# First input projection of a two-block kernel: from normalised input to raw input times the norm's weight, scaled when tiles leave PSUM

## The chip, the cores and the metric

The kernel runs on one core of a Trainium2 chip. A core has five engines that run their own instruction lists side by side: TensorE (PE; its weight loads are shown as PEld), VectorE (DVE), ScalarE (ACT), GpSimd (POOL) and SyncE (SP), which here issues the transfers. They wait for each other through semaphores. The metric is device time in microseconds (us) of one execution; lower is better. Times of a kernel are the median of several executions.

## What is computed

The reference runs two transformer blocks one after the other on one sequence of 1024 tokens with 1024 features, all in float32. Only the beginning of the first block, and the first product of the second block's modulation, bear on the change:

```python
def rmsnorm(x, g):
    y = xf * lax.rsqrt(jnp.mean(xf * xf, axis=-1, keepdims=True) + EPS) * g
h = rmsnorm(x, attn_pre_norm[l])
proj = h @ w_in[l]                       # queries, keys, values of three attentions
# second block, much later:
mod = jax.nn.silu(c) @ w_ada[l] + b_ada[l]
```

The inverse root in `rmsnorm` is one number per token. It can be multiplied into `x` ahead of the product, or into the rows of `proj` behind it; both give the same `proj` up to rounding.

## The kernel before

Every large product is done in three passes for precision: each operand is split into a high part (rounded to a shorter format by a copy) and a low part (the operand minus its high part), and TensorE adds high·high, high·low and low·high in one PSUM bank. So an operand costs one copy (on ACT) and one subtraction (on DVE or POOL) before TensorE can use it. The input `xT` lies with features on the 128 partitions in eight slices k = 0..7 of 128 x 1024 tokens, and comes in four transfers of 1 MB. PSUM has eight banks of 128 x 512.

The stage around the change is the first 250 us. In the order of each engine's list:

SP (L495 to L533) issues the small parameters, `xT` in four parts with the store of a bias line between them (L503 to L507), the value weights `wv` (1.5 MB, L509), the bias line back in turned order (`mflip`, L511), then the modulation weights: eight parts `adaA[k]` of 1 MB (L512 to L523), and the weights of the input projection `w_in` into two slots (L530). The slots and some `adaA` parts share memory, so some of these wait for TensorE (`s_au` counts the parts it has used).

ACT squares the eight slices (`squares(0)`, L1371), DVE adds the squares up (`sums(0)`, L1950). TensorE turns the sum into a mean per token (`mean(0)`, L682: 16 records of matmuls with one column, in bank 6), ACT takes the root (L1378), DVE the inverse and puts it on a diagonal (L1962, L1963), TensorE spreads it over all partitions (`spread(0)`, L689), and ACT copies that to SBUF (L1382). Then DVE multiplies `xT` by the norm's weight and the inverse root (L2006), ACT makes the high part `n_hi` (L1430), DVE the low part `n_lo` (L2011), in sixteen pieces of 128 x 512. POOL makes the low part of the value weights in one instruction (L2611).

TensorE's list: ten matmuls that only keep its clock up (`keep_clock(10)`, L791), `mean(0)`, two of four matmuls that turn the bias (L788), `spread(0)`, the other two, four steps of the modulation (L770, each four float32 matmuls of 512 columns, shown as eight records), the value projection (L803 to L815), four more steps of the modulation, and then thirteen tiles of the input projection (L818 to L838). The value projection has four tiles t with two halves h, eight units of eight slices k with three matmuls of 384 columns. An input tile has two halves of eight slices with three matmuls of 512 columns, 48 in all.

Around the input tiles, ACT makes the high part of the weights for tile n (`first_high`, L1399) when tile n-2 is through, POOL the low part (`first_low`, L2607). Each tile's left half leaves PSUM through DVE (L1994, L2026), its right half through ACT (L1414, L1451). A tile may start when the tile two before it has left PSUM. Two more norms are worked in: for the second, ACT squares tiles 0 and 1 behind tile 2, DVE adds the two squares in its list behind its own half of tile 3 (`sums(1)`, L2040, one addition L1950 and a tiny copy L1956), and TensorE does `mean(1)` directly behind tile 3 (L835, L836) and `spread(1)` behind tile 4:

```python
if t in (3, 5):
    mean(1 if t == 3 else 2)      # PE, L836; waits for the sum of squares from DVE
...
if t == 3:                        # DVE, L2039, behind its evacuation of tile 3
    sums(1)
    diagonal(1)
```

Behind the last tile TensorE waits for both halves of tile 12 and goes on with the rotation of a key (`swapped`, L843).

Of the kernel before, what the change touches and what calls it, by code (L numbers as in the profile page):

```python
# [15 lines left out]
P = 128  # L16
# [40 lines left out]
def bass_two_blocks(nc, T):  # L57
# [3 lines left out]
    with ExitStack() as ctx:  # L61
# [65 lines left out]
        mflip = view3(128, SWA_H, 256)  # L127
# [35 lines left out]
        adaA = [view(kb, 2 * D) for kb in (16, 24, 0, 8, 156, 184, 176, 192)]  # L163
# [108 lines left out]
        s_h = sem("normalised")  # L272
# [47 lines left out]
        s_n1 = sem("first_input_normalised")  # L320
# [58 lines left out]
        FIRST_ADA = [1] * KT  # L379

# [113 lines left out]
        def _(sp):  # L494
# [7 lines left out]
            sp.dma_start(extm, T["extmask"]).then_inc(par, 16)  # L502
            for i in range(4):  # L503
                if i == 2:
                    sp.wait_ge(s_bls, 1)
                    sp.dma_start(ext_d.ap(), exts).then_inc(s_bld, 16)
                sp.dma_start(xT[:, 2 * i:2 * i + 2, :], T["xT"][:, 2 * i:2 * i + 2, :]).then_inc(xl[i], 16)  # L507
            ada = T["w_ada_2"].rearrange("l (k p) n -> (l k) p n", p=P)
            sp.dma_start(wv, T["w_in_v"]).then_inc(extra, 16)  # L509
            sp.wait_ge(s_bld, 16)  # L510
            sp.dma_start(mflip, bass.AP(ext_d, 0, [[1, P], [384, 8], [1, 256]])).then_inc(s_bias, 16)  # L511
            for k in (0, 1, 2, 3, 4, 7):  # L512
                sp.dma_start(adaA[k], ada[k, :, 0:2 * D]).then_inc(s_al[k], 16)
            sp.wait_ge(s_bc, 1)
# [3 lines left out]
            for i in range(7):  # L518
                if i < 2:
                    sp.wait_ge(s_au, 3 + i)  # L520
                if i == 2:
                    sp.wait_ge(s_h, KT)
                    sp.dma_start(adaA[5], ada[5, :, 0:2 * D]).then_inc(s_al[5], 16)  # L523
# [147 lines left out]
        def _(pe):  # L671
# [108 lines left out]
            def modulations(ks):  # L780

                for k in ks:
                    modulation(k, adaA[k], (s_al[k], 16), 4, 4).then_inc(s_au if k < KT - 1 else s_ad, 1)
# [7 lines left out]
            keep_clock(10)  # L791
            mean(0)
            pe.wait_ge(s_bias, 16)
            bias_turned(range(2))
            spread(0)
            bias_turned(range(2, 4)).then_inc(s_flip, 1)
# [3 lines left out]
            modulations(range(4))  # L800
            pe.wait_ge(extra, 16)
            pe.wait_ge(s_ilo, 1)
            for t in range(4):  # L803
                if t == 0:
                    pe.wait_ge(s_n1, KT + 1)
                if t == 2:
                    pe.wait_ge(s_h, KT)
                for h in range(2):
                    tile_free(T_V + t, h)
                    out, rows = ps[:, 2 * (t % 2) + h, 0:384], slice((2 * t + h) * P, (2 * t + h + 1) * P)  # L810
                    for k in range(KT):
                        pe.matmul(out, n_hi[:, k, rows], v_hi[:, k, :], start=(k == 0), stop=False)
                        pe.matmul(out, n_hi[:, k, rows], v_lo[:, k, :], start=False, stop=False)
                        m = pe.matmul(out, n_lo[k][:, rows], v_hi[:, k, :], start=False, stop=(k == KT - 1))
                    m.then_inc(tps, 1)  # L815
            modulations(range(4, KT))

# [538 lines left out]
        def _(act_e):  # L1356
# [35 lines left out]
            squares(0, lambda k: xT[:, k, :], lambda k: [(xl[k // 2], 16)])  # L1392
# [10 lines left out]
            act_e.wait_ge(extra, 16)  # L1403
            act_e.activation(v_hi[:, 0:KT // 2], wv[:, 0:KT // 2], ACT.Copy)
            root(0)
            act_e.activation(v_hi[:, KT // 2:KT], wv[:, KT // 2:KT], ACT.Copy).then_inc(s_ihi, 1)
            spread(0)
            act_e.wait_ge(s_flip, 2)
            act_e.activation(swab.rearrange("p a b -> p (a b)"), banks(0, 2048), ACT.Copy)

            def half1(t, out, scale=None):

                act_e.wait_ge(tps, 2 * t + 2)
                return act_e.activation(out[0], out[1], ACT.Copy, scale=scale) if scale else act_e.activation(out[0], out[1], ACT.Copy)  # L1414
# [5 lines left out]
            def v_tile(t):  # L1420

                g = T_V + t
                half1(g, (swav[:, 2 * t + 1, :], ps[:, b1(g), 0:P]))
                act_e.activation(VH[:, 2 * t + 1, 0:256], ps[:, b1(g), P:384], ACT.Copy).then_inc(eva, 1)

            for half in range(2):
                for k in range(KT):
                    part = slice(half * HALF, (half + 1) * HALF)
                    act_e.wait_ge(s_n1, half * KT + k + 1)
                    act_e.activation(n_hi[:, k, part], xT[:, k, part], ACT.Copy).then_inc(s_nhi, 1)  # L1430
                    if half and k == 6:
                        v_tile(0)
            v_tile(1)
            for n in range(2):
                first_high(n)
            for t in range(2, 4):
                v_tile(t)
# [3 lines left out]
            for t in range(13):  # L1441
                g = T_IN + t
                src = ps[:, b1(g), :]
                if t < 2:
                    half1(g, (cq[:, t, hi], src)).then_inc(eva, 1)
                elif t == 2:
                    half1(g, (ckv[:, hi], src)).then_inc(eva, 1)
                elif t < 7:
                    dst, h = (QH, 2 * (t - 3)) if t < 5 else (KH, 2 * (t - 5))
                    half1(g, (dst[0:HD, h, hi], src[0:HD]), HD ** -0.5 if t < 5 else None)  # L1450
                    act_e.activation(dst[0:HD, h + 1, hi], src[HD:P], ACT.Copy, scale=HD ** -0.5 if t < 5 else 1.0).then_inc(eva, 1)  # L1451
                elif t == 7:
                    half1(g, (swak[:, hi], src)).then_inc(eva, 1)
                elif t < 12:
                    act_e.wait_ge(s_h, KT + 2 + 1)
                    half1(g, (swaq[:, t - 8, hi], src), HD ** -0.5).then_inc(eva, 1)
                else:
                    half1(g, (krope[64:96, hi], src[64:96]))
                    act_e.activation(flog[0:4, hi], src[0:4], ACT.Identity, bias=fbias[0:4]).then_inc(eva, 1)
# [477 lines left out]
        def _(v):  # L1937
# [47 lines left out]
            sums(0)  # L1985
            rs = inverse(0)
# [9 lines left out]
            def v_tile(t):  # L1996

                g = T_V + t
                half0(g, swav[:, 2 * t, :], ps[:, b0(g), 0:P])
                v.tensor_copy(VH[:, 2 * t, 0:256], ps[:, b0(g), P:384]).then_inc(evv, 1)  # L2000

            for half in range(2):
                part = slice(half * HALF, (half + 1) * HALF)
                for i in range(KT + 1):
                    if i < KT:
                        v.scalar_tensor_tensor(xT[:, i, part], xT[:, i, part], col("attn_pre", i), rs[:, part], ALU.mult, ALU.mult).then_inc(s_n1, 1)  # L2006
                    if half and i == 6:
                        v_tile(0)
                    if i:
                        v.wait_ge(s_nhi, half * KT + i)  # L2010
                        m = v.tensor_tensor(n_lo[i - 1][:, part], xT[:, i - 1, part], n_hi[:, i - 1, part].bitcast(F32), ALU.subtract)  # L2011
                        if half:
                            m.then_inc(s_h, 1)
            for t in range(1, 4):
                v_tile(t)
            for t in range(13):
                g = T_IN + t
                src = ps[:, b0(g), :]
                if t < 2:
                    half0(g, cq[:, t, lo], src).then_inc(evv, 1)  # L2020
                elif t == 2:
                    half0(g, ckv[:, lo], src).then_inc(evv, 1)
                elif t < 7:
                    dst, h = (QH, 2 * (t - 3)) if t < 5 else (KH, 2 * (t - 5))
                    half0(g, dst[0:HD, h, lo], src[0:HD], HD ** -0.5 if t < 5 else None)
                    v.tensor_scalar(dst[0:HD, h + 1, lo], src[HD:P], HD ** -0.5 if t < 5 else 1.0, None, ALU.mult).then_inc(evv, 1)  # L2026
                elif t == 7:
                    half0(g, swak[:, lo], src).then_inc(evv, 1)
                elif t < 12:
# [855 lines left out]
```

## Time and profile before

| | us |
|---|---|
| median of 3 executions | 2589.52 |
| lowest, highest | 2587.97, 2590.65 |
| the profiled execution, its own time | 2590.66 |
| its span in the trace | 2588.8 |
| TensorE busy, share of the span | 2452.7 (95%) |
| VectorE busy | 1610.7 (62%) |
| ScalarE busy | 1254.0 (48%) |
| GpSimd busy | 689.7 (27%) |
| TensorE's clock in the 40 slices of the span | nearly always at full speed |

A page of the profile gives busy time by engine, slices of the span, the transfer queues, the chain of work that ended last, and the costliest groups of instructions; the trace behind it is asked for the same by stretch, engine or line. The profiled execution lasted 1.86 us longer than its span, and 1.14 us longer than the median. A name such as L836 is a line of the kernel. A busy time of a matmul is longer than the distance to the next one, since they overlap.

### The profile page before, as it was taken

To read this page: it belongs to the slowest core of one execution; us is meant where nothing else is said; L and a number is where in the kernel's file an instruction comes from. 1 tells how busy PE (TensorE), PEld (TensorE's weight loads), DVE (VectorE), ACT (ScalarE), POOL (GpSimd) and SP (SyncE) were. 2 spreads that over 40 slices of the span, in tenths; PEclk is the share of its full clock that TensorE was granted. 3 is DMA by queue.
4 is the path that set the end of the run, shared out by engine and by line. 5 is a ranking of instruction groups with operands and counts; after the bars stand their busy time and mean duration, and the time that the engine had idled before them with its cause. 6 is when DMAs were issued, how large, how long until landed. Compare 5 with 4: busy or idle time off the path is not lost.

```text
span 2588.8 us, 32543 instructions
## 1 busy us (share of the span) xinstructions
PE 2452.7 (95%) x11378; PEld 1918.5 (74%) x11378; DVE 1610.7 (62%) x2439; ACT 1254.0 (48%) x1852; POOL 689.7 (27%) x396
## 2 busy tenths in 40 slices
PE   8999899999999999999999999999997999999996
PEld 5787567777778788777778777765764888888884
DVE  5032887756643367665432635588247999999997
ACT  4121554434543323343433421376344888888886
POOL 1222100113434477334456222121220110111100
PEclk9999999999999999999999999999998999999997
DMA  7100000022222264222223111000138999999996
GB/s 279 49 33 17 34 1 1 1 114 82 82 82 97 97 230 146 80 82 84 95 98 114 66 65 49 33 1 1 67 117 316 402 387 386 397 386 390 396 361 219
DMA packets 86601, 384.06 MB, mean 148 GB/s; under 512 B 7980, under 2 KB 9180, under 8 KB 71520
## 3 DMA queue, kind: packets, MB, share of 16 engines
q1 hardware_dynamic: 81744, 365.25, 37.5%
q0 software_dynamic: 4752, 17.43, 2.5%
q8 instruction: 63, 1.03, 0.2%
q14 instruction: 42, 0.34, 0.0%
HBM read 361.60 MB, written 21.05 MB: 148 GB/s over the span
## 4 chain that ended last, share of the span: by engine, by line
PE 72%; issue 11%; DVE 8%; POOL 4%; ACT 4%; DMA 1%; POOLq 0%; SPq 0%; DVEq 0%; ACTq 0%
PE ps L947 10%; PE ps L949 10%; PE ps L948 10%; PE ps L1299 7%; PE ps L1301 7%; PE ps L1300 7%; POOL w_lo L2667 4%; PE ps L756 3%; PE ps L902 2%; PE ps L826 2%; PE ps L828 2%; PE ps L827 2%; PE ps L748 2%; PE ps L1149 1%; PE ps L770 1%
## 5 line engine op out<-in xcount | busy, mean ns | idle before, releaser
L2667 POOL TENSOR_TENSOR w_lo<-arena,w_hi 128x1024 fp32r<-128x1024 f32 x188 | 462.7, 2462 | 746.4 <-ACT w_hi L1544 742.2
L2543 DVE TENSOR_TENSOR e_lo<-arena,e_hi 128x1024 fp32r<-128x1024 f32 x384 | 454.2, 1221 | 45.4 <-ACT e_hi L1875 34.1
L1875 ACT ACTIVATE e_hi<-arena 128x1024 fp32r<-128x1024 f32 x384 | 404.1, 1062 | 103.1 <-PE ps L1301 103.1
L1544 ACT ACTIVATE w_hi<-arena 128x1024 fp32r<-128x1024 f32 x188 | 198.4, 1055 | 362.9 <-PE ps L949 362.9
L947 PE MATMUL ps<-h_hi,w_hi 128*128 128x512 f32 x848 | 342.6, 404 | 21.4 <-POOL w_lo L2667 11.7
L948 PE MATMUL ps<-h_lo,w_hi 128*128 128x512 f32 x848 | 335.9, 396 | 0.0
L949 PE MATMUL ps<-h_hi,w_lo 128*128 128x512 f32 x848 | 335.9, 396 | 0.0
L947 PEld LDWEIGHTS ps<-h_hi,w_hi 128*128 128x128 f32 x848 | 162.9, 192 | 66.1 <-issue 28.1
L1299 PE MATMUL ps<-e_hi,x_hi 128*128 128x512 f32 x512 | 202.2, 395 | 3.0 <-DVE x_lo L2538 2.6
L1301 PE MATMUL ps<-e_lo,x_hi 128*128 128x512 f32 x512 | 199.5, 390 | 0.0
L1300 PE MATMUL ps<-e_hi,x_lo 128*128 128x512 f32 x512 | 199.3, 389 | 0.0
L949 PEld LDWEIGHTS ps<-h_hi,w_lo 128*128 128x128 f32 x848 | 162.6, 192 | 35.3
L948 PEld LDWEIGHTS ps<-h_lo,w_hi 128*128 128x128 f32 x848 | 163.3, 193 | 33.6 <-issue 1.2
L2234 DVE SCALAR_TENSOR_TENSOR arena<-ps,cols,arena 128x511 f32<-128x511 f32 x88 | 63.8, 746 | 198.0 <-ACT arena L1631 198.0
L947 PE MATMUL ps<-a_hi,w_hi 128*128 128x512 f32 x352 | 138.0, 392 | 3.5 <-DVE arena L2248 3.5
L948 PE MATMUL ps<-act_lo,w_hi 128*128 (+1 forms) x352 | 137.6, 391 | 0.0
L949 PE MATMUL ps<-a_hi,w_lo 128*128 128x512 f32 x352 | 137.6, 391 | 0.0
L1950 DVE TENSOR_TENSOR arena<-arena 128x512 f32<-128x512 f32 (+2 forms) x85 | 85.7, 1008 | 72.7 <-ACT arena L1371 68.6
L1631 ACT ACTIVATE arena<-ps,cols 128x512 f32<-128x512 f32 x88 | 63.6, 773 | 136.5 <-PE ps L949 135.7
L2781 POOL DMA_INDIRECT residual_rows<-arena,tiny x15 | 27.3, 1821 | 356.7 <-DVE arena L2550 356.7
L1299 PEld LDWEIGHTS ps<-e_hi,x_hi 128*128 128x128 f32 x512 | 96.2, 188 | 22.4 <-DVE x_lo L2538 2.9
L1301 PEld LDWEIGHTS ps<-e_lo,x_hi 128*128 128x128 f32 x512 | 96.1, 188 | 20.3
(372 smaller groups left out, 5094.4 us busy)
## 6 DMA issues: line engine op xcount, KB each, us to landing
arena<-in_w_up SPq DMA_DIRECT2D x108, 1024.0 KB, 7.0
arena<-in_w_down SPq DMA_DIRECT2D x86, 1024.0 KB, 7.2
arena<-in_w_gate SPq DMA_DIRECT2D x64, 1024.0 KB, 9.4
arena<-in_w_in SPq DMA_DIRECT2D x18, 1024.0 KB, 4.8
arena<-in_w_out SPq DMA_DIRECT2D x16, 1024.0 KB, 4.7
arena<-in_w_ada SPq DMA_DIRECT2D x12, 1024.0 KB, 12.1
arena<-in_w_ada SPq DMA_DIRECT2D x24, 512.0 KB, 6.8
routed_rows<-arena SPq DMA_DIRECT2D x8, 520.0 KB, 2.6
```

The lines of the kernel that those rows point to most:

```text
L756: i = pe.matmul(ps[:, value_bank(w, isdense(w)), 0:HD], probsT[w % 2][:, j * P:(j + 1) * P], group(w)[2](w % 8, j), start=(j == 0), stop=( ...
L947: pe.matmul(out, w_hi[:, q, w], hi, start=start, stop=False)
L948: pe.matmul(out, w_hi[:, q, w], lo, start=False, stop=False)
L949: return pe.matmul(out, w_lo[:, q, w], hi, start=False, stop=stop)
L1299: pe.matmul(out, hi[:, k, :], e_hi[:, r, w], start=(k == 0), stop=False)
L1300: pe.matmul(out, lo[:, k, :], e_hi[:, r, w], start=False, stop=False)
L1301: m = pe.matmul(out, hi[:, k, :], e_lo[:, r, w], start=False, stop=(k == KT - 1))
L1544: act_e.activation(w_hi[:, q, :], slot[c][:, q * D:(q + 1) * D], ACT.Copy).then_inc(s_whi, 1)
L1875: act_e.activation(e_hi[:, (2 * sl + a) % RING, :], slot[sl][:, a * D:(a + 1) * D], ACT.Copy).then_inc(s_ehi, 1)
L1950: v.tensor_tensor(sm[:, 0:n], sm[:, 0:n], sqs[k % 2][:, 0:n], ALU.add).then_inc(s_add, 1)
L2543: v.tensor_tensor(e_lo[:, r, :], slot[sl][:, a * D:(a + 1) * D], e_hi[:, r, :].bitcast(F32), ALU.subtract).then_inc(s_elo, 1)
L2667: gp.tensor_tensor(w_lo[:, q, :], slot[c][:, q * D:(q + 1) * D], w_hi[:, q, :].bitcast(F32), ALU.subtract).then_inc(s_wlo, 1)
```

## The change

The value and input projections take the raw input times the norm's weight. ACT makes `n_hi` from `xT` in one step per slice, between the squares, and DVE makes `n_lo` in one step per slice, between the additions. For slices 4 to 7 the low part is written over the slice itself, so it waits for the slice's square. The inverse root is multiplied in when tiles leave PSUM: for values it is one number per partition, for the thirteen input tiles it is a row `rs0` of 1024 tokens, and DVE does both halves of these tiles. The value weights are loaded ahead of the input, their low part is made half by DVE, half by POOL. TensorE does the first two value tiles (four units) slice by slice as the parts become ready, then the other two unit by unit, with `mean(0)` and `spread(0)` between their matmuls, and then all eight steps of the modulation with the bias turned between them. The modulation parts and the turned bias get other places and other waits in the transfer list.

The diff, cut to its core:

```diff
 # SP
+            sp.dma_start(wv, T["w_in_v"]).then_inc(extra, 16)
             for i in range(4):
                 sp.dma_start(xT[:, 2 * i:2 * i + 2, :], T["xT"][:, 2 * i:2 * i + 2, :]).then_inc(xl[i], 16)
+            sp.wait_ge(s_bls, 1)
+            sp.dma_start(ext_d.ap(), exts).then_inc(s_bld, 16)
+            for k in range(4):
+                sp.dma_start(adaA[k], ada[k, :, 0:2 * D]).then_inc(s_al[k], 16)
...
             for i in range(7):
                 if i < 2:
-                    sp.wait_ge(s_au, 3 + i)
+                    sp.wait_ge(s_au, 5)
 # TensorE
-            keep_clock(10)
-            mean(0)
...
+            keep_clock(6)
+            pe.wait_ge(s_n1, 2)
+            for k in range(KT):
+                if k == KT // 2:
+                    pe.wait_ge(s_ilo, 1)
+                pe.wait_ge(s_nhi, k + 1)
+                for u in range(4):
+                    value_product(u // 2, u % 2, k, False)
+                pe.wait_ge(s_h, k + 1)
+                for u in range(4):
+                    m = value_product(u // 2, u % 2, k, True)
...
+            for t in range(2, 4):
+                for h in range(2):
+                    if t == 3:
+                        pe.wait_ge(eva if h else evv, 1)
+                    for k in range(KT):
+                        if (t, h, k) == (2, 1, 2):
+                            mean(0)
+                        if (t, h, k) == (3, 0, 4):
+                            spread(0)
+                        value_product(t, h, k, False)
+                        m = value_product(t, h, k, True)
...
+            modulations(range(2))
+            pe.wait_ge(s_bias, 16)
+            bias_turned(range(2, 4))
+            modulations(range(2, 4))
+            bias_turned(range(2)).then_inc(s_flip, 1)
             modulations(range(4, KT))
 # ACT
+            act_e.activation(v_hi[:, 0:KT // 2], wv[:, 0:KT // 2], ACT.Copy).then_inc(s_n1, 1)
+            act_e.activation(v_hi[:, KT // 2:KT], wv[:, KT // 2:KT], ACT.Copy).then_inc(s_ihi, 1)
+            def first_input_high(k):
+                act_e.wait_ge(xl[k // 2], 16)
+                act_e.activation(n_hi[:, k, :], xT[:, k, :], ACT.Copy, scale=col("attn_pre", k)).then_inc(s_nhi, 1)
+            squares(0, lambda k: xT[:, k, :], lambda k: None, {k: (lambda k=k: first_input_high(k)) for k in range(KT)})
...
             for t in range(13):
...
                 if t + 2 < 13:
                     first_high(t + 2)
 # DVE
+            def first_input_low(ks):
+                for k in ks:
+                    if k < 4:
+                        v.wait_ge(s_nhi, k + 1)
+                    else:
+                        v.wait_ge(s_sq, k + 1)
+                    v.scalar_tensor_tensor(n_lo[k], xT[:, k, :], col("attn_pre", k), n_hi[:, k, :].bitcast(F32), ALU.mult, ALU.subtract).then_inc(s_h, 1)
+            sums(0, {1: lambda: first_input_low(range(3))} | {i: (lambda i=i: first_input_low((i + 1,))) for i in range(2, KT - 1)})
...
+                def scaled(dst, r, scale=1.0):
+                    if scale == 1.0:
+                        return v.tensor_tensor(dst, ps[r, out, :], rs0[r, hs], ALU.mult)
+                    return v.scalar_tensor_tensor(dst, ps[r, out, :], scale, rs0[r, hs], ALU.mult, ALU.mult)
...
+                elif t < 7:
+                    scaled(dst[0:HD, n, hs], slice(0, HD), scale)
+                    scaled(dst[0:HD, n + 1, hs], slice(HD, P), scale).then_inc(done, 1)
...
+                else:
+                    vc_.link(scaled(flog[0:4, hs], slice(0, 4)))
+                    v.tensor_scalar(flog[0:4, hs], flog[0:4, hs], fbias[0:4], None, ALU.add)
+                    scaled(krope[64:96, hs], slice(64, 96)).then_inc(done, 1)
             for t in range(13):
+                for h in range(2):
+                    first_tile(t, h)
...
                 if t == 3:
                     sums(1)
                     diagonal(1)
 # POOL
-            gp.wait_ge(s_dg, 1)
             gp.wait_ge(s_ihi, 1)
-            gp.tensor_tensor(v_lo[:], wv, v_hi[:].bitcast(F32), ALU.subtract)
+            gp.tensor_tensor(v_lo[:, KT // 2:KT], wv[:, KT // 2:KT], v_hi[:, KT // 2:KT].bitcast(F32), ALU.subtract)
```

## Rows read from the trace of the kernel before

**Rows 1.** Chain that ended last, first 250 us: start us, us, engine tile line.

```profile
21.95 3.57 PE ps L682 x16
...
33.63 13.82 PE ps L770 x32
47.46 0.37 PE ps L812
80.97 13.82 PE ps L770 x32
94.79 0.43 PE ps L826
...
138.54 1.68 PE ps L682 x16
...
152.34 1.98 PE ps L689 x16
...
245.34 0.59 ACT arena L1414
...
246.67 1.99 PE ps L843 x4
```

**Rows 2.** ACT in order of time: start us, us, instruction, idle before and its releaser.

```profile
9.15 2.00 ACT L1371 ACTIVATE arena<-arena 128x1024 f32<-128x1024 f32 x2 [0.98 <-DMA arena<-in_xT]
...
15.34 2.00 ACT L1371 ACTIVATE arena<-arena 128x1024 f32<-128x1024 f32 x2 [1.71 <-DMA arena<-in_xT]
17.80 1.06 ACT L1371 ACTIVATE arena<-arena 128x1024 f32<-128x1024 f32 x1 [0.45 <-DMA arena<-in_xT]
...
21.55 1.47 ACT L1404 ACTIVATE v_hi<-arena 128x1536 fp32r<-128x1536 f32 x1
...
138.58 0.59 ACT L1414 ACTIVATE arena<-ps 64x512 f32<-64x512 f32 x1 [7.44 <-PE ps L828]
...
139.68 1.04 ACT L1399 ACTIVATE w_hi<-arena 128x1024 fp32r<-128x1024 f32 x1
```

**Rows 3.** DVE in order of time, its first norm and around tile 3.

```profile
26.10 1.22 DVE L1963 SCALAR_TENSOR_TENSOR arena<-tiny,const 128x1024 f32<-128x1024 f32 x1
...
133.83 0.69 DVE L2026 TENSOR_SCALAR arena<-ps 64x512 f32<-64x512 f32 x1
134.45 1.21 DVE L1950 TENSOR_TENSOR arena<-arena 128x1024 f32<-128x1024 f32 x1
135.76 0.15 DVE L1956 COPY tiny<-tiny 128x1 f32<-128x1 f32 x1
...
141.28 2.99 DVE L1963 SCALAR_TENSOR_TENSOR arena<-tiny,const 128x1024 f32<-128x1024 f32 x1
```

**Rows 4.** POOL in order of time, value weights and the weights of tile 5.

```profile
27.41 6.67 POOL L2611 TENSOR_TENSOR v_lo<-arena,v_hi 128x3072 fp32r<-128x3072 f32 x1 [26.96 <-DVE arena L1963]
...
140.80 2.40 POOL L2607 TENSOR_TENSOR w_lo<-arena,w_hi 128x1024 fp32r<-128x1024 f32 x1 [9.07 <-ACT w_hi L1399]
```

**Rows 5.** Costliest groups and transfers on the page: busy us, mean ns; KB, us to landing.

```profile
L2234 DVE SCALAR_TENSOR_TENSOR arena<-ps,cols,arena 128x511 f32<-128x511 f32 x88 | 63.8, 746 | 198.0 <-ACT arena L1631 198.0
...
arena<-in_w_in SPq DMA_DIRECT2D x18, 1024.0 KB, 4.8
```

**Rows 6.** Stretches: us, busy of PE, PEld, DVE, ACT, POOL, granted clock, DMA share, GB/s.

```profile
17.00:21.00 4.00, 0.68 (x2) 0.00 (x0) 3.69 (x4) 3.31 (x4) 0.00 (x0) 0.98 0.97 401
21.00:31.00 10.00, 9.05 (x30) 6.98 (x31) 2.22 (x4) 3.65 (x5) 3.59 (x1) 0.50 1.03 408
558.00:562.00 4.00, 1.70 (x8) 1.05 (x7) 1.05 (x2) 3.16 (x5) 3.23 (x2) 1.00 0.00 0
```

**Rows 7.** PE in order of time behind a wait in a later stage.

```profile
641.06 0.50 PE L947 MATMUL ps<-m_swa,w_hi 128*128 128x512 f32 x1 [1.86 <-POOL w_lo L2667]
...
642.10 0.63 PE L948 MATMUL ps<-m_swa,w_hi 128*128 128x512 f32 x1
...
645.51 0.40 PE L947 MATMUL ps<-m_dense,w_hi 128*128 128x512 f32 x1
```

More of the change, by code:

```diff
@@ L799, in _ @@
             pe.wait_ge(s_rs, 1)
[L800 to L815, printed above, removed]
+            pe.wait_ge(evv, 3)
+            pe.wait_ge(eva, 3)
+            modulations(range(2))
+            pe.wait_ge(s_bias, 16)
+            bias_turned(range(2, 4))
+            modulations(range(2, 4))
+            pe.wait_ge(evv, 4)
+            pe.wait_ge(eva, 4)
+            bias_turned(range(2)).then_inc(s_flip, 1)
             modulations(range(4, KT))
+            pe.wait_ge(s_n1, 3)
             for t in range(13):
@@ L1402, in _ @@
             act_e.activation(apad[:, 0:1], epst, ACT.Sqrt)
-            act_e.wait_ge(extra, 16)
-            act_e.activation(v_hi[:, 0:KT // 2], wv[:, 0:KT // 2], ACT.Copy)
             root(0)
[L1406 to L1409, printed above, removed]
             def half1(t, out, scale=None):
                 act_e.wait_ge(tps, 2 * t + 2)
-                return act_e.activation(out[0], out[1], ACT.Copy, scale=scale) if scale else act_e.activation(out[0], out[1], ACT.Copy)
+                return act_e.activation(out[0], out[1], ACT.Copy, scale=scale) if scale is not None else act_e.activation(out[0], out[1], ACT.Copy)
             def b1(t):
@@ L1422, in v_tile @@
                 g = T_V + t
[L1423 to L1432, printed above, removed]
-            v_tile(1)
+                at, scale = VALUE_BANK[t] + 1, rms[0][:, 2 * t + 1:2 * t + 2]
+                half1(g, (swav[:, 2 * t + 1, :], ps[:, at, 0:P]), scale)
+                act_e.activation(VH[:, 2 * t + 1, 0:256], ps[:, at, P:384], ACT.Copy, scale=scale).then_inc(eva, 1)
+            act_e.wait_ge(s_dg, 1)
+            v_tile(0)
+            v_tile(1)
+            spread(0)
+            for t in range(2, 4):
+                v_tile(t)
+            act_e.wait_ge(s_flip, 2)
+            act_e.activation(swab.rearrange("p a b -> p (a b)"), banks(0, 2048), ACT.Copy).then_inc(s_n1, 1)
             for n in range(2):
                 first_high(n)
-            for t in range(2, 4):
-                v_tile(t)
             act_e.wait_ge(s_ad, 1)
@@ L1441, in _ @@
             for t in range(13):
[L1442 to L1459, printed above, removed]
                 if t + 2 < 13:
@@ L1998, in v_tile @@
                 g = T_V + t
[L1999 to L2013, printed above, removed]
@@ L2014, in _ @@
-            for t in range(1, 4):
-                v_tile(t)
-            for t in range(13):
[L2017 to L2029, printed above, removed]
+                at, scale = VALUE_BANK[t], rms[0][:, 2 * t:2 * t + 1]
@@ L2619, in _ @@
             gp.wait_ge(s_h, 8)
+            gp.wait_ge(s_flip, 2)
             gp.memset(KH[64:96, 0:4, :], 0.0).then_inc(s_aug, 1)
```

71 lines of the change are left out of this document (46 added, 25 removed).

## The prediction, made before the change was run

> **What bounds the kernel now.** I read the page's engine shares first: TensorE is busy for 95% of the span, so what counts is when TensorE waits or runs at a lower clock. The chain of waits over the first 250 us [rows 1] shows the stage of the change as one TensorE line: the mean at 21.95, four modulation steps at 33.63, the value projection at 47.46, four more steps at 80.97, the first input tile at 94.79, then tiles without a gap. The tile loop has 48 matmuls a tile: tiles 0 to 3 take 138.54 - 94.79 = 43.75 us for 192 matmuls, 0.228 us each; the value projection takes 80.97 - 47.46 = 33.5 us for 192, 0.1745 each. So before 94.79 time is lost in two ways: TensorE has nothing useful until about 22 us, and it then runs at the lower clock. The stretches [rows 6] show both: 0.68 us of work in 17 to 21, then a granted clock of 0.50 (1.2 instead of 2.4 GHz) in 21 to 31. The change is worth what it moves the first tile ahead, less what it puts in the way behind.
>
> **The first stage after the change.** It is a chain through ACT and DVE, worked out slice by slice.
>
> Loads: input parts are taken up at 9.15, 15.34 and 17.80, the last two 2.46 us apart for 1 MB [rows 2]. The value weights (1.5 MB, 3.7 us) now go first, so they land near 10.4 and the four parts of the input at 12.9, 15.3, 17.8, 20.2. ACT makes two halves of v_hi at 1.47 [rows 2]: done at 13.4. Then each slice is a high part and a square, 1.0 each (2.00 for two [rows 2]). No part of the input is late for this.
>
> POOL makes half the value weights' low part, half of 6.67 us [rows 4], from 13.5 to 17.0. A DVE step that falls beside such a POOL step is held up: the diagonal took 1.22 us alone at 26.10 and 2.99 at 141.28 [rows 3], where POOL worked from 140.80 to 143.20 [rows 4] and DVE ended 1.07 us later. So the first low part on DVE (due at 14.5) ends at 18.1, the next two at 19.3 and 20.5 (1.22 each, as the undisturbed diagonal), the first addition (1.21 [rows 3]) at 21.7.
>
> From then on the lists lock each other. Square k waits for addition k-2 of the list, the low part of slice k >= 4 waits for square k, and the next addition stands behind that low part on DVE. One slice costs 1.06 + 1.22 + 1.21 and about 0.1 for passing on, 3.6 us. Square 3 can start at 21.8, square 4 at 24.1 (behind one more low part and addition), squares 5, 6 and 7 at 27.7, 31.3 and 34.9, and the last low part ends at 37.3. TensorE needs 12 matmuls a slice, 2.1 us, so it keeps up and ends its last four at 38.0. The sum of squares is ready at 39.9, when TensorE is in the next unit.
>
> Then come 96 matmuls (16.75), the mean (1.68) and the spread (1.98 [rows 1]): 58.4. The eight modulation steps are 2 x 13.82 [rows 1], and four bias matmuls, of the same kind as the 32 records of a group of four steps, 8 records of 0.43: 31.1 in all. The first tile starts at 89.5 instead of 94.79: **5.2 us gained**. Its weights: the transfer goes out with the fifth modulation step, 10.4 us before the tile starts, and takes 4.8 [rows 5], then a copy (1.04 [rows 2]) and POOL's 2.40 [rows 4]: 2.1 us to spare, so it costs nothing; if the transfer took twice as long it would cost 2.7. The memsets and steps that POOL is moved past lie beside TensorE's tiles.
>
> The bounds: if POOL's step does not hold up DVE here, the chain is 0.8 us shorter, and with DVE steps back to back at 1.1 another 1 us: 7 gained. If every hand-over costs 0.3 more, over five slices, 3.5 gained. The scale on value tiles needs the diagonal before unit seven, about half a microsecond ahead of it; being late costs at most 1.5. Together 2.5 to 7.
>
> **Tile 3.** This is the step that I price highest against the change. Before, DVE evacuated only the left half of tile 3, while TensorE was still on the right half: two pieces at 133.83 and behind, the addition of the two squares at 134.45, the copy that reports the sum at 135.76 [rows 3]. The mean followed tile 3 at 138.54 [rows 1] without a wait. Now both halves stand before the addition in DVE's list, and the right half can only leave when TensorE has ended it. So TensorE, which does the mean directly behind tile 3, waits for two scaled evacuations (0.75 each by the nearest row of that form, 746 ns [rows 5]), the addition and the copy. Without anything else that is 1.5 + 1.2 + 0.25 = 2.9 us. But ACT no longer evacuates, so where its weight copy for tile 5 began at 139.68, behind evacuations from 138.58 [rows 2], it now starts at once and POOL's 2.40 us step [rows 4] runs from 1.1 to 3.5 us behind the tile. The addition, due at 1.5, falls beside it and ends 1.07 behind it, at 4.6; with the copy **4.9 us** of waiting. I take this, since the diagonal at 141.28 is the same meeting of the same engines at the same place.
>
> The clock is the second part of this price. The wait is longer than the gap before 21.95, which lowered the clock [rows 6], and much longer than the 1.86 us ahead of 641.06 [rows 7], behind which eight matmuls from 642.10 to 645.51 took 0.426 each instead of 0.228: 1.6 us lost. And what follows the wait is the mean, 16 records of one column, which took 3.57 us at the lower clock and 1.68 at the higher [rows 1]: 1.9 more. Tile 4 then runs slow for a time; rows 7 price that at 1.6, the first stage (clock low from the end of the mean at 25.5 until 31) at about 2.8. I take 2.0: **3.9 us**, with bounds 0 (the clock holds, as it did with 1.70 us of work in 558 to 562 [rows 6]) and 4.7. The mean behind tile 5 has a whole tile for its sum and keeps its place.
>
> **The last tile.** TensorE goes on when both halves have left PSUM: 245.34 to 246.67 [rows 1], two ACT steps beside which DVE was idle. Now DVE does three in a row (0.75, about 0.5 and 0.7), 2.0 instead of 1.35: **0.65 us**, bounds 0.2 and 1.2. ACT's table load, which stood behind its evacuation, is hidden either way by DVE's next step. The other evacuations on DVE (0.75 to 1.5 a half) lie beside 5.5 us of matmuls.
>
> **The sum.** -5.2 + 4.9 + 3.9 + 0.65 = +4.25 us against the profiled execution's 2590.66: 2594.9. That execution is 1.14 above the median; against the median 2589.52 the forecast is **2593.8**. A measurement of this kernel can tell about 0.2% (5.2 us) from no change: the forecast lies within it, on the slow side. The bounds of the terms taken singly give -7 + 2.9 + 0 + 0.2 = -3.9 and -2.5 + 4.9 + 4.7 + 1.2 = +8.3.
>
> **Rivals.**
>
> *The stall is small.* Either POOL's step does not meet the addition, or the clock holds. Then tile 3 costs 2.9 with a shorter fall of the clock (2.4), or 4.9 alone. For it: 558 to 562 kept its clock through a poor stretch [rows 6]. Against it: 141.28 [rows 3]. Sum -5.2 + 5.1 + 0.65, about +0.5: 2590.
>
> *Slower: the value stage starves TensorE of its clock.* From slice 5 on TensorE works 2.1 of every 3.6 us, in thin bursts. If its clock falls there, 12 matmuls take 4.2 us, more than the chain's 3.6, so TensorE becomes the bound for three slices (1.8), its last four matmuls take 0.7 more, and the next unit starts slow as in rows 7 (1.6): +4.1, sum +8.3, **2597.9**, slower than before. It decides in the place between 28 and 40 us: a granted clock of 0.50 there that lasts into the next unit. For it: rows 7, where a gap of 1.86 was enough. Against it: gaps here are 1.5 us each, and 558 to 562, with less work than here, kept 1.00 [rows 6]. The Trainium skill, page "TensorE: Matmul & The Clock Gate", section "HAM oscillation — how this bites in real kernels", tells of a loop that waited before every K tile and lost its clock at each one, and advises doing all K tiles of one output tile in one go. By that rule this rival is what happens, since the change turns the first two value tiles from the one order into the other; the trace so far agrees only in part, with one gap that cost the clock (1.86 us [rows 7]) and one poor stretch that did not [rows 6].
>
> *Faster: no wait behind tile 3.* If TensorE meets the sum in time after all, or the wait is covered by something that I overlook, only the gain and the last tile stay: -4.5, 2585; with the short first stage -6.4, 2583. Against it: the order of the two lists.
>
> *The change doesn't do what it says* would show as a first tile at 94 or later, for instance if the input's parts come later behind the value weights than 12.9 to 20.2: then tile 3 and the last tile are pure loss, +9.5, 2599. The load rates of rows 2 speak against it.
>
> **Chances.** Forecast 0.48, small stall 0.23, starved clock 0.19, no wait 0.07, late first tile 0.03. Of the forecast's own spread (2590 to 2597) some 0.17 lies above 2594.7, with the two slow rivals 0.38 slower. Of the no-wait case 0.04, with a long tail of the gains, lies below 2584.3: I say 0.06 faster. 0.56 is left for within 0.2%. The range, 2586 to 2599, leaves out most of the no-wait case and the ends of the slow ones.
>
> **What will show it.** In the changed profile: the first tile starts at 88 to 91; squares 4 to 7 come 3.6 us apart with low part and addition between; TensorE's mean behind tile 3 shows 3 to 5 us of idle time released by DVE's tiny copy, and a granted clock of 0.50 for some microseconds behind it; the key's rotation starts 2 us behind tile 12. The prediction fails if the mean behind tile 3 starts without a wait, if the clock between 14 and 58 us is low, or if the first tile starts outside 87 to 93.

## The result and the profile after

The changed kernel takes 2598.97 us (median of 6 runs, 2594.61 to 2603.22) against 2590.09 (2587.79 to 2593.95) for the kernel before on the same chip: a ratio of 1.0032, 95% interval 1.0018 to 1.0046, or 8.3 us slower (4.7 to 11.9). The forecast was 2593.8, 4.25 us slower. The profiled execution lasted 2598.81, with a span of 2597.0.

The first stage, in the chain that ended last of the changed kernel (start us, us, engine, tile, line), to be read against [rows 1]:

```profile
14.37 6.16 DVE n_lo L2006 x3
20.53 1.15 DVE arena L1961
...
31.12 1.07 ACT arena L1398
32.25 1.17 issue
33.42 1.23 DVE arena L1961
34.67 1.07 ACT arena L1398
35.77 1.29 DVE n_lo L2006
...
58.31 6.96 PE ps L774 x16
...
89.89 0.43 PE ps L853
```

It is the chain of low part, addition and square that was forecast: squares every 3.55 us, the first tile at 89.89 instead of 94.79. The three low parts at 14.37 take 6.16 instead of about 3.8, since POOL worked from 13.38 to 17.05 beside them:

```profile
13.38 3.67 POOL L2639 TENSOR_TENSOR v_lo<-arena,v_hi 128x1536 fp32r<-128x1536 f32 x1 [12.93 <-ACT v_hi L1421]
```

Around tile 3 three engines' lists in order of time (start us, us, instruction, idle before and its releaser) are to be read against [rows 3, 4] and the mean of [rows 1]. DVE:

```profile
133.69 1.39 DVE L2038 SCALAR_TENSOR_TENSOR arena<-ps,arena 64x512 f32<-64x512 f32 x2 [4.05 <-PE ps L855]
135.11 3.19 DVE L1961 TENSOR_TENSOR arena<-arena 128x1024 f32<-128x1024 f32 x1
138.41 0.15 DVE L1967 COPY tiny<-tiny 128x1 f32<-128x1 f32 x1
```

POOL:

```profile
134.88 2.34 POOL L2636 TENSOR_TENSOR w_lo<-arena,w_hi 128x1024 fp32r<-128x1024 f32 x1 [8.47 <-ACT w_hi L1435]
```

TensorE, here, behind tile 4 (the small matmuls of L781) and at the key's rotation, which stood at 246.67 in [rows 1]:

```profile
138.70 3.54 PE L686 MATMUL ps<-const,arena 128*128 128x1 f32 x16 [5.05 <-DVE tiny L1967]
...
154.68 1.15 PE L781 MATMUL ps<-const,arena 2*128 2x2 f32 x16
...
250.77 3.50 PE L870 MATMUL ps<-arena,const 32*128 32x512 f32 x4 [1.98 <-DVE arena L2037]
254.21 12.39 PE L710 MATMUL ps<-arena 128*128 128x512 f32 x24
```

The same mean and the same small matmuls in the execution of [rows 1]:

```profile
138.38 1.84 PE L682 MATMUL ps<-const,arena 128*128 128x1 f32 x16
...
151.20 1.15 PE L777 MATMUL ps<-const,arena 2*128 2x2 f32 x16
```

And the stretches behind both waits, with the granted clock third from the end, as in [rows 6]:

```profile
138.00:142.00 4.00, 3.30 (x16) 3.33 (x16) 0.46 (x2) 0.00 (x0) 0.00 (x0) 0.56 0.79 264
142.00:146.00 4.00, 4.00 (x13) 3.19 (x13) 1.43 (x2) 0.27 (x1) 0.00 (x0) 0.59 0.00 0
250.00:254.00 4.00, 3.23 (x4) 0.96 (x4) 1.92 (x3) 1.91 (x2) 0.00 (x0) 0.64 0.00 0
254.00:258.00 4.00, 4.00 (x6) 1.73 (x6) 3.57 (x3) 1.48 (x2) 0.00 (x0) 0.51 0.00 0
```

The addition stands beside POOL's step and ends 1.08 us behind it (138.30 against 137.22); [rows 3, 4] had 1.07. TensorE waits 5.05 us, then does the mean in 3.54 instead of 1.84. The wait at the last tile is 1.98 instead of 1.37, and the four rotation matmuls behind it take 3.50 instead of 1.98. The rotation starts 250.77 - 246.67 = 4.10 us later than before, the next tiles (L710, 248.58 before) 5.63 later, the span ends 8.2 later. So half of the loss was there at the rotation, as forecast, and half arises behind it, in code that the change does not touch.

### The profile page after: what moved, and what is told of

Its sections match the earlier page's. It is cut to its first block, busy times and chain, and to the rows that moved or that the text cites. A ratio compares the mean times of both kernels' runs of the same rounds, so it can differ in the third digit from the quotient of the medians.

```text
span 2597.0 us, 32491 instructions
## 1 busy us (share of the span) xinstructions
PE 2450.8 (94%) x11370; PEld 1916.9 (74%) x11370; DVE 1613.5 (62%) x2436; ACT 1244.1 (48%) x1826; POOL 682.7 (26%) x396
## 4 chain that ended last, share of the span: by engine, by line
PE 72%; issue 11%; DVE 8%; POOL 4%; ACT 4%; DMA 1%; POOLq 0%; SPq 0%; DVEq 0%; ACTq 0%
PE ps L974 10%; PE ps L976 9%; PE ps L975 9%; PE ps L1326 7%; PE ps L1328 7%; PE ps L1327 7%; POOL w_lo L2696 4%; PE ps L760 3%; PE ps L929 2%; PE ps L853 2%; PE ps L855 2%; PE ps L854 2%; PE ps L752 2%; PE ps L1176 2%; DVE arena L1961 1%
```

## Experiments

The first eight kernels were timed in two series of four, each against the kernel before on the same chip. "Rotation" is the start of the key's rotation in the profiled execution: 246.67 before, 250.77 after the change.

**1. The sum of squares ahead of the right half of tile 3.**

```diff
 # changed kernel, DVE, first_tile(3, h), behind its wait
+                    if t == 3 and h == 1:
+                        sums(1)
...
                 if t == 3:
-                    sums(1)
                     diagonal(1)
```

> VectorE adds the two squares of the second norm ahead of the right half of tile 3 instead of behind it. Theory (the sum's report behind tile 3 is what the change costs): the mean starts without a wait, where the changed kernel waited 5.05 us; it takes 1.7 instead of 3.5 us and tile 4 runs at 2.4 GHz from its start (1.55 us). So the key's rotation starts 8.5 us earlier than in the changed kernel, 4.4 us earlier than in the kernel before, and the time is 2588 to 2592, ratio to before 0.997 to 1.000. Rival (the later stages got slower by themselves, tile 3 is a small part): the time stays at 2594 or more, ratio 1.0015 or more.

Measured: 2589.34 us, ratio 0.9996 (0.9986 to 1.0006). DVE's list, then TensorE's:

```profile
129.90 1.23 DVE L1961 TENSOR_TENSOR arena<-arena 128x1024 f32<-128x1024 f32 x1
131.23 0.15 DVE L1967 COPY tiny<-tiny 128x1 f32<-128x1 f32 x1
133.92 1.39 DVE L2038 SCALAR_TENSOR_TENSOR arena<-ps,arena 64x512 f32<-64x512 f32 x2 [2.54 <-PE ps L855]
```

```profile
133.72 1.84 PE L686 MATMUL ps<-const,arena 128*128 128x1 f32 x16
...
242.64 2.97 PE L870 MATMUL ps<-arena,const 32*128 32x512 f32 x4 [1.98 <-DVE arena L2037]
245.54 12.92 PE L710 MATMUL ps<-arena 128*128 128x512 f32 x24
```

The mean has no wait and runs at the full clock; the rotation comes 8.13 us earlier than in the changed kernel, and the ratio falls by 0.0036, 9.3 us. The order of two entries in DVE's list was the whole cost of tile 3: from the mean to the small matmuls behind tile 4 it is 12.82 us here (146.54 - 133.72), as in the kernel before (151.20 - 138.38). At the rotation this kernel is 4.0 us ahead of the kernel before, at its end only 1.0 (between 3.6 ahead and 1.6 behind).

**2. TensorE kept busy through the wait.**

```diff
 # changed kernel, TensorE, behind tile 3
+                if t == 3:
+                    keep_clock(5)
                 if t in (3, 5):
                     mean(1 if t == 3 else 2)
```

> The changed kernel with five dummy float32 matmuls of 512 columns (some 4.3 us) on TensorE ahead of the mean behind tile 3, where it waits 5.05 us anyway. Theory (wait and clock are two prices): the report of the sum comes as late as before, but the granted clock stays at 2.4 GHz, the mean takes 1.7 instead of 3.5 us and tile 4 10.9 instead of 12.5: 3.4 us less than the changed kernel's 2599, 2594 to 2597. Rival (the lower clock is not from this wait): the clock falls all the same, no gain.

Measured: 2596.39 us, ratio 1.0023 (1.0013 to 1.0033). TensorE's list and two stretches of it:

```profile
133.73 4.45 PE L679 MATMUL ps<-const 128*128 128x512 f32 x10
138.86 1.95 PE L686 MATMUL ps<-const,arena 128*128 128x1 f32 x16 [0.68 <-DVE tiny L1969]
```

```profile
138.00:141.00 3.00, 2.32 (x19) 2.10 (x19) 0.70 (x2) 0.15 (x1) 0.00 (x0) 1.00 0.83 259
141.00:145.00 4.00, 4.00 (x12) 3.14 (x11) 1.43 (x2) 0.11 (x1) 0.00 (x0) 0.57 0.17 70
```

Less than was expected: the mean ran at the full clock (1.95), but the clock fell behind it all the same, and tile 4 paid as before. The rotation came 1.3 us earlier, not 3.4. That the wait costs clock is shown for the mean; busy matmuls ahead of a thin mean were not enough for the tile.

**3. POOL's step moved out of the addition's way.**

```diff
 # changed kernel, ACT, its loop over tiles
             for t in range(13):
+                if t == 3:
+                    root(1)
                 if t + 2 < 13:
                     first_high(t + 2)
```

> The changed kernel, but ScalarE takes the second norm's root before it copies the weights of tile 5, so that GpSimd's subtraction for tile 5 starts behind the mean and not beside VectorE's addition. Theory (the addition is held up by GpSimd's step): the addition takes 1.2 instead of 3.19 us, the wait behind tile 3 is 3.0 to 3.1 instead of 5.05; with the clock still falling the gain is 2.0 us, 2596 to 2598; if the shorter wait keeps the clock, 5 us. Rival (GpSimd is innocent, the addition is slow for another reason): 3.19 and 5.05 stay.

Measured: 2597.28 us, ratio 1.0020 (1.0011 to 1.0028). DVE's list, then TensorE's:

```profile
135.21 1.23 DVE L1963 TENSOR_TENSOR arena<-arena 128x1024 f32<-128x1024 f32 x1
136.54 0.15 DVE L1969 COPY tiny<-tiny 128x1 f32<-128x1 f32 x1
```

```profile
136.84 3.47 PE L686 MATMUL ps<-const,arena 128*128 128x1 f32 x16 [3.09 <-DVE tiny L1969]
```

POOL's step now runs at 141.63. The addition takes 1.23 instead of 3.19, the wait 3.09 instead of 5.05: the 2.0 us of the meeting, as priced from [rows 3, 4]. The Trainium skill, page "SBUF — State Buffer", section "Who interferes with whom", says that a VectorE step with two SBUF inputs and a GpSimd step that reads SBUF lock each other out, whoever issues first keeping the path; 3.19 beside POOL and 1.23 alone agree with it. A wait of 3.09 still cost the clock.

**4. Each addition ahead of the next low part, in the first stage.**

```diff
 # changed kernel, DVE
-            sums(0, {1: lambda: first_input_low(range(3))} | {i: (lambda i=i: first_input_low((i + 1,))) for i in range(2, KT - 1)})
+            sums(0, {1: lambda: first_input_low(range(3))} | {i: (lambda i=i: first_input_low((i,))) for i in range(3, KT)})
```

> The changed kernel with another order of VectorE's steps in the first stage: each addition stands ahead of the next low part instead of behind it, so that square k+1 no longer waits for a low part that itself waits for square k. Theory (the lists lock each other at 3.55 us a slice): squares come 2.5 us apart, the last low part ends near 34 instead of 37, the first tile starts at 86.5 to 87.5 instead of 89.9; the time is 2.5 to 3.5 us less than the changed kernel's, 2594 to 2597. Rival (TensorE's own 2.1 us a slice and its clock set the end of this stage): the first tile stays at 89 or later.

Measured: 2596.87 us, ratio 1.0019 (1.0010 to 1.0028). DVE's list:

```profile
25.39 1.28 DVE L2006 SCALAR_TENSOR_TENSOR n_lo<-arena,cols,g_hi 128x1024 fp32r<-128x1024 f32 x1
26.58 1.22 DVE L1961 TENSOR_TENSOR arena<-arena 128x1024 f32<-128x1024 f32 x1
27.72 1.28 DVE L2006 SCALAR_TENSOR_TENSOR n_lo<-arena,cols,g_hi 128x1024 fp32r<-128x1024 f32 x1
```

DVE now works without a gap, a slice every 2.33 us instead of 3.55; the first tile starts at 86.40 (row start; 89.82 in the changed kernel), 3.4 us earlier. The lists did lock each other.

**5. The key's rows first in the right half of the last tile.** In each of the four kernels some 3 us more were lost behind the rotation than in the kernel before. The second series looks for these.

```diff
 # changed kernel, DVE, first_tile(12, h)
+                    if h:
+                        scaled(krope[64:96, hs], slice(64, 96)).then_inc(s_bf, 1)
                     vc_.link(scaled(flog[0:4, hs], slice(0, 4)))
-                    v.tensor_scalar(flog[0:4, hs], flog[0:4, hs], fbias[0:4], None, ALU.add)
-                    scaled(krope[64:96, hs], slice(64, 96)).then_inc(done, 1)
+                    last = v.tensor_scalar(flog[0:4, hs], flog[0:4, hs], fbias[0:4], None, ALU.add)
+                    if not h:
+                        last = scaled(krope[64:96, hs], slice(64, 96))
+                    last.then_inc(done, 1)
 # TensorE, ahead of the rotation
-            pe.wait_ge(eva, T_UQ)
+            pe.wait_ge(s_bf, 2)
```

> The changed kernel; for the right half of the last tile DVE scales the key's 32 rows first, and TensorE goes on with the rotation behind that one step (0.69 us) instead of three. In the changed kernel the wait there was 1.98 us (1.37 before), the four rotation matmuls then took 3.50 us instead of 1.98, and a clock of 0.50 came behind it. Theory (the longer wait costs the clock there, some 2 us more than the 0.65 that I had priced): the wait falls to about 0.9 us, the rotation takes about 2 us, the tiles behind it start 2.5 us earlier, and the whole is about 2.5 us faster than the changed kernel: 2596.5. Rival (the clock falls there anyway, the matmuls of the rotation being too thin to hold it): the tiles start 1 us earlier, the whole 2598.

Measured: 2595.56 us, ratio 1.0022 (1.0014 to 1.0031). TensorE's list:

```profile
249.71 0.40 PE L855 MATMUL ps<-g_hi,w_lo 128*96 128x512 f32 x1
250.89 1.98 PE L870 MATMUL ps<-arena,const 32*128 32x512 f32 x4 [0.78 <-DVE arena L2037]
252.80 12.26 PE L710 MATMUL ps<-arena 128*128 128x512 f32 x24
```

The wait is 0.78 and the rotation is done at the full clock. But the clock falls here too, only later: 0.50 from 254 to 257, and the 24 matmuls at 252.80 take 12.26 where they took 10.57 in kernel 6, whose clock held. So the rival is right in part: a shorter wait does not always keep the clock. From tile 12's last matmul to the first tile behind it (252.80) it takes 3.09 us, against 254.21 - 248.39 = 5.82 in the changed kernel: 2.7 less. End to end the ratio is 0.0010 lower, 2.6 us; as a difference of two ratios that alone is no more than a hint.

**6. The three orders together.** Experiments 1, 4 and 5 in one kernel.

> The changed kernel with three orders turned: the sum of the squares of tiles 0 and 1 ahead of the right half of tile 3, in the first stage each addition ahead of the next low part, and the key's rows first in the right half of the last tile. Singly the first two brought the rotation 8.1 and 2.3 us forward (3.4 of the second up to the first tile). Theory (the costs are separate and add up): the first tile starts at about 86.5, the mean behind tile 3 has no wait, the rotation starts at about 238.5, 8 us ahead of the kernel before, and the whole takes 2584 if that stays, 2587 if 3 us are lost behind it as in the four runs so far: faster than before in both cases. Rival (what is gained ahead of the rotation is given back in later stages, whatever its size): 2590 or more, no change from the kernel before.

Measured: **2583.40 us (2578.19 to 2585.98), ratio 0.9973 (0.9962 to 0.9984)**: 7.0 us faster than the kernel before (4.1 to 9.8). TensorE's list:

```profile
237.85 1.98 PE L870 MATMUL ps<-arena,const 32*128 32x512 f32 x4 [0.78 <-DVE arena L2037]
239.75 10.57 PE L710 MATMUL ps<-arena 128*128 128x512 f32 x24
```

The rotation is 8.8 us ahead of the kernel before. The rival, that later stages give back any gain, falls. Some 2 us of the 8.8 are not seen at the end, but the interval reaches 9.8, so it is not shown that they are lost.

**7. The kernel before with the last tile's part of the change alone.**

```diff
 # kernel before, ACT, tile 12: nothing left to do
-                    half1(g, (krope[64:96, hi], src[64:96]))
-                    act_e.activation(flog[0:4, hi], src[0:4], ACT.Identity, bias=fbias[0:4]).then_inc(eva, 1)
 # DVE, tile 12, behind the left half
+                    v.wait_ge(eva, g)
+                    v.wait_ge(tps, 2 * g + 2)
+                    vc_.link(v.tensor_copy(flog[0:4, right_half], right[0:4]))
+                    v.tensor_scalar(flog[0:4, right_half], flog[0:4, right_half], fbias[0:4], None, ALU.add)
+                    v.tensor_copy(krope[64:96, right_half], right[64:96]).then_inc(eva, 1)
```

> The kernel before with the last tile's part of the change alone: DVE evacuates the right half of tile 12 in three steps, ACT nothing of it. Theory (the longer wait costs the clock): the wait ahead of the rotation grows from 1.37 to about 2.0 us, the rotation takes about 3 us or more instead of 1.98, the tiles behind it start about 2 us later than before, and the whole is about 2 us slower: 2594 against 2592. Rival (only the wait counts): the rotation starts 0.65 us later, takes 1.98, and the whole differs by 0.65 us, too little to be told.

Measured: 2593.22 us, ratio 1.0011 (1.0001 to 1.0021), 2.8 us slower (0.3 to 5.4). TensorE's list:

```profile
246.40 2.83 PE L843 MATMUL ps<-arena,const 32*128 32x512 f32 x4 [2.05 <-DVE arena L2038]
```

The wait is 2.05, the rotation 2.83, and the tiles behind it start 5.21 us behind tile 12's last matmul, against 3.67 in [rows 1]'s execution: more than the wait. The interval reaches down to 0.3, so the end-to-end time alone leaves room for the rival.

**8. A pure shift of the kernel before.**

```diff
 # kernel before, TensorE, behind the mean of tile 3
+                if t == 3:
+                    keep_clock(5)
```

> The kernel before with five float32 matmuls more that only keep TensorE busy, directly behind the mean of the second norm, behind tile 3: a pure shift of 4.3 us at the full clock, with no wait and nothing else changed. In the runs so far each kernel came out about 3 us worse at its end than at the key's rotation. Theory A (any shift of the later stages against each other costs some 3 us, by where their low-clock stretches fall): rotation 4.3 us later, the whole about 7 us slower, 2599. Theory B (what is lost behind the rotation comes from the change's own last tile and its waits): the whole is 4.3 us slower, 2596.5, ratio 1.0017.

Measured: 2594.94 us, ratio 1.0019 (1.0010 to 1.0028), 4.9 us slower (2.6 to 7.3) for 4.3 us of added matmuls (mean to small matmuls 17.10 instead of 12.82). A shift costs about its size, as theory B says; the 7 us of theory A lie at the interval's end, so a smaller cost of that kind is not excluded. What the trace adds is a second look at the unchanged first stage and last tile:

```profile
249.65 3.05 PE L845 MATMUL ps<-arena,const 32*128 32x512 f32 x4 [1.37 <-ACT arena L1461]
```

With the same wait of 1.37 as in [rows 1] the rotation took 3.05 here and 1.99 there. So one profile of each kernel does not tell what the last tile costs, nor what the first stage gains: here the first tile starts at 93.41 by its row, in kernel 7 at 93.77, in the execution of [rows 1] at 94.72.

**9 to 11. Further profiles of both kernels, unchanged.**

> The kernel before, unchanged, for another profiled execution. Open is how much of the loss beyond the rotation is the last tile's clock, and how much the one execution of before that the gain was taken from. If that execution was late in its first stage, the first input tile starts here at 93.4 to 93.9 instead of 94.79. If the shorter wait of 1.37 us at the last tile usually keeps the clock, the rotation takes 1.98 us and the stretch from tile 12's last matmul to the next rotation 15.8; if it loses the clock as often, 3 us and 17.4.

> As the run before it, one more execution: first tile at 93.4 to 93.9 if the first profile was a late one; 15.8 us behind tile 12 if a wait of 1.37 keeps the clock, 17.4 if it does not.

> The changed kernel, unchanged, for another profiled execution: first tile at 89.9 in every execution if its first stage does not depend on the clock, a wait of 1.98 us at the last tile and 18.0 us behind tile 12 if that wait always costs the clock; 16 or less if it does so only at times.

Measured: single executions of 2590.99 and 2585.20 us for the kernel before, 2599.88 for the changed one. One more execution of the kernel before on this chip, of which no trace is kept, took 2595.30. TensorE's list at the last tile, of 9, 10 and 11 in that order:

```profile
246.77 1.98 PE L843 MATMUL ps<-arena,const 32*128 32x512 f32 x4 [1.37 <-ACT arena L1459]
248.68 10.57 PE L706 MATMUL ps<-arena 128*128 128x512 f32 x24
```

```profile
246.05 2.34 PE L843 MATMUL ps<-arena,const 32*128 32x512 f32 x4 [1.37 <-ACT arena L1459]
248.31 11.86 PE L706 MATMUL ps<-arena 128*128 128x512 f32 x24
```

```profile
251.37 3.07 PE L870 MATMUL ps<-arena,const 32*128 32x512 f32 x4 [1.99 <-DVE arena L2037]
254.37 12.82 PE L710 MATMUL ps<-arena 128*128 128x512 f32 x24
```

All traces of the last tile side by side; "behind it" is from the start of tile 12's last matmul to the start of the next rotation, with 24 matmuls between:

| kernel | wait | rotation | behind it |
|---|---|---|---|
| before | 1.37 | 1.98 | 15.77 |
| before (9) | 1.37 | 1.98 | 14.08 |
| before (10) | 1.37 | 2.34 | 15.73 |
| shift (8) | 1.37 | 3.05 | 17.42 |
| before with the change's last tile (7) | 2.05 | 2.83 | 18.11 |
| changed | 1.98 | 3.50 | 18.04 |
| changed (11) | 1.99 | 3.07 | 18.04 |
| sum first (1) | 1.98 | 2.97 | 18.04 |
| TensorE kept busy (2) | 1.98 | 3.03 | 18.04 |
| POOL later (3) | 1.98 | 3.29 | 18.04 |
| additions first (4) | 1.98 | 2.33 | 16.35 |
| key first (5) | 0.78 | 1.98 | 15.19 |
| three orders (6) | 0.78 | 1.98 | 13.49 |

The mean is 15.75 behind a wait of 1.37 and 17.81 behind one of 2: the last tile costs 2.1 us, a rough figure, since the four executions with 1.37 lie 3.3 us apart. Behind the wait of 2 the clock fell all seven times. Behind that of 1.37 it fell in three of four: the 24 matmuls between took 12.26, 11.86 and 12.85 us, and 10.57 in execution 9, where the clock held. So the answer to both expectations is in between: neither 15.8 always nor 17.4 as often.

The first tile by its row starts at 94.72, 94.81, 94.09, 93.77 and 93.41 in the five executions of the old first stage (mean 94.16), and at 89.82 to 90.05 in the six of the changed one that have its list order (mean 89.97). The first profile was not a stray: one more of the five, 94.81, is like it.

## Why the prediction was right and where it fell short

The measured 2598.97 lies at the very end of the range, 2586 to 2599, and the loss is about twice the 4.25 us that were forecast. By its median it is slower than 0.2%, to which the prediction gave 0.38 against 0.56 for within 0.2%. That the time lies inside the range, by 0.03 us, is luck; the mechanisms of the forecast were there, but the clock was left out of the price at the last tile.

**First stage: right as a schedule, generous as a gain.** The first tile was forecast at 89.5 and came at 89.89; the 3.6 us a slice (3.55 measured), the last low part at 37.3 (37.05) and the modulation at 58.4 (58.31) came out too, and experiment 4 shows the lock of the two lists by opening it. But the gain was taken against one execution of the kernel before, and the old stage varies. The stretch from 29 to 31 us shows with what, first in the execution of [rows 1], then in runs 9, 10 and 7 (granted clock third from the end):

```profile
29.00:31.00 2.00, 2.00 (x11) 2.00 (x10) 0.00 (x0) 0.00 (x0) 2.00 (x1) 0.50 0.99 414
```

```profile
29.00:31.00 2.00, 2.00 (x11) 2.00 (x10) 0.00 (x0) 0.00 (x0) 2.00 (x1) 0.50 0.98 414
```

```profile
29.00:31.00 2.00, 2.00 (x16) 1.72 (x16) 0.00 (x0) 0.00 (x0) 2.00 (x1) 0.98 1.02 430
```

```profile
29.00:31.00 2.00, 2.00 (x18) 1.98 (x17) 0.00 (x0) 0.01 (x1) 2.00 (x1) 1.00 1.01 426
```

Where the clock is back by 29 us the first tile starts by 0.6 to 1.4 us earlier. By the means the change gains 94.16 - 89.97 = 4.2 us instead of the forecast 5.2. The old stage's time has the clock in it, the changed one's does not.

**Tile 3: right.** Forecast 4.9 us of wait and 3.9 for the clock; measured 5.05, then 1.70 on the mean (3.54 instead of 1.84) and 1.45 on tile 4, in all 15.98 us from the mean to the small matmuls behind tile 4 instead of 12.82. One profile understates this: in run 11 and kernels 4 and 5, with the same wait of 5.05, that stretch took 16.33, 17.06 and 17.15. From tile 3's last matmul to the same place it is 13.05 us before and 21.42, 21.77, 22.50 and 22.59 in the four, so wait and clock cost 9.0 us in the mean, where 8.8 were forecast. Experiment 1 takes all of it away, 3 takes POOL's share away, 2 the mean's.

**Last tile: the term that was mis-sized.** It was put at 0.65 for the wait alone, bounds 0.2 and 1.2; the wait did cost 0.61. The clock behind it was priced at tile 3 but not here, and with it the last tile costs 2.1 by the table, 2.8 (0.3 to 5.4) end to end in experiment 7. What made tile 3 dear, a wait followed by thin matmuls (32 rows here, one column there), stood at this place in the kernel before already. The prediction's rows end at the rotation's full-speed 1.99; the stretch behind it, in the same execution, shows the lower clock behind a wait of 1.37:

```profile
250.00:254.00 4.00, 4.00 (x7) 1.57 (x6) 3.90 (x4) 1.38 (x2) 1.49 (x2) 0.63 0.00 0
```

**The sum.** -4.2 + 9.0 + 2.1 = +6.9 us, against a forecast of +4.25 and a measured 8.3 (4.7 to 11.9). The errors are 1.0 in the first stage, 1.4 at the last tile, and 0.2 at tile 3. Open stays what lies between 6.9 and 8.3, which the interval covers. The first two profiled executions of the kernels wander against each other in later stages, from +2.6 at 911 us to +8.65 at 2004; but two executions of the same kernel before, [rows 1]'s and 10, do that as well, by 5.9 us up to 1486. One step stands out: between 1986 and 2013 us the changed kernel falls 3.9 us further behind, with a granted clock of 0.50 from 2009 to 2012, where it was 1.00 before. The same step, 3.9 to 4.1 us, is in run 11 and in kernels 1 and 3; it is missing in kernels 2, 4, 5 and 6 and in all five executions of the old first stage. Whether it comes with the change or by chance is not shown.

**The rivals.** The measured time lies next to that of the starved clock (2597.9), but its mechanism is not what happened. This stage did not lose its clock at each wait: it was at 1.00 from 24 us to the end of the value projection, though TensorE waited for its slices. It fell once, from 19.0 to 22.4, behind the gap of 16.4 to 18.2 (a low clock between 14 and 58 was one of the prediction's signs of failing), and in kernel 5 from 18.2 to 21.7; in kernels 1 to 4, 6 and run 11 not at all between 14 and 35. The first tile came at 89.8 to 90.1 with such a fall and without one, where the order of the lists was the same. The Trainium skill, page "TensorE: Matmul & The Clock Gate", section "HAM oscillation — how this bites in real kernels", on which this rival stood, tells of waits of some 3 to 5 us. Those of this stage were 1.0 to 2.1, so it does not test the page's loop. The small stall and the missing wait fall with the 5.05; the late first tile falls with the 89.89.

## What to carry to other kernels

Moving an evacuation to another engine puts it into that engine's list ahead of what already stands there; look for a small result behind it that TensorE waits for, and put that result first. Three such changes of order, with no work added or taken out, turned a kernel 0.32% slower than its predecessor into one 0.27% faster. Price every lengthened wait with the clock of what follows it (the two waits that cost the clock here stood ahead of thin matmuls; that the thinness decides is not shown), and take the base of a gain from more than one execution where the clock moves in the stretch that is replaced.

## What the hardware showed that was not expected

- A clock that fell behind a busy TensorE: in experiment 2 it was 1.00 up to 141.0 us, through ten records without a gap and the mean behind a gap of 0.68, and 0.57 in 141 to 145, where nothing waited.
- The same wait of 1.37 us ahead of the same four matmuls, which took 1.98, 1.98, 2.34 and 3.05 us in four executions, and the 24 behind them 12.26, 10.57, 11.86 and 12.85: whether a short wait costs the clock, and when, changes from one execution to the next.
- Much the same wait with two outcomes: 1.98 to 2.05 us ahead of the thin rotation cost the clock seven times of seven, 1.5 to 2.1 us ahead of the value projection's low products at 18 us two times of eight. What differs is what stands behind the wait, but also what ran ahead of it; which of the two decides is not shown.
- A poor stretch that kept the clock: in the changed kernel TensorE waited for the last slices (1.02 us ahead of the low products at 33.56, 1.17 ahead of those at 37.10) at a granted clock of 1.00.
